# Expert weights on two queues: ScalarE issues the two down units of the next expert, SyncE the four up units

### What does this kernel compute?

```
hcat = xblk @ w_up[e] + b_up[e]                      # 1024 x 2048
x_glu = minimum(hcat[:, 0::2], 7); x_lin = clip(hcat[:, 1::2], -7, 7)
act = x_glu * sigmoid(1.702 * x_glu) * (x_lin + 1.0)
y = act @ w_down[e] + b_down[e]                      # 1024 x 1024
out[token] += gate * y
```

### What was edited?

In the loop's rounds SyncE leaves out D4 and D5 (`BY_SCALAR` names the units 2 and 3 whose places they take). ScalarE issues both in its step, behind the copy of the second bank, which has waited for U3. For this its loop over steps becomes a loop over rounds for experts 4 to 19 with the issues, a second loop over rounds without them for experts 20 to 27, three steps in straight code and the last step as before. It loads three step counts from `n_steps` at the beginning of the block where it loaded one.

```diff
         RING_UNIT = LAST - PLACES
+        BY_SCALAR = (2, 3)
...
             with sp.Fori(0, rounds - 4) as q:
                 for j in range(ROUND * UNITS):
-                    reload(q, j)
+                    if j % UNITS not in BY_SCALAR:
+                        reload(q, j)
...
-        def act_step(act, i, last=False):
+        def act_step(act, i, last=False, r=None):
 
             act.wait_ge(first_mm, i + 1)
             act.activation(up_rows[:, 0, :], U[0][:, :], ACT.Copy).then_inc(up_out, 1)
             act.wait_ge(unit_mm, i * UNITS + 4)
             act.activation(up_rows[:, 1, :], U[1][:, :], ACT.Copy).then_inc(up_out, 1)
+            if r is not None:
+                for released in BY_SCALAR:
+                    load(act, PLACES + r * UNITS + released, (i + 1) % N_EXPERTS)
             for b in range(2):
...
-            last = last_step(act)
-            with act.Fori(ROUND, last) as i:
-                act_step(act, i)
+            early, final, last = early_round(act), last_round(act), last_step(act)
+            with act.Fori(1, early) as q:
+                for r in range(ROUND):
+                    act_step(act, q * ROUND + r, r=r)
+            with act.Fori(early, final) as q:
+                for r in range(ROUND):
+                    act_step(act, q * ROUND + r)
+            for r in range(ROUND - 1):
+                act_step(act, final * ROUND + r)
             act_step(act, last, True)
```

### What did one profiled run look like?

One profiled execution on the slowest core, in us unless ns is written; L12 is line 12 of the kernel. 1 busy time (PEld: TensorE's weight loads), 2 busy tenths in 40 slices (PEclk: granted clock), 3 DMA queues, 4 the chain that ended last, 5 costly groups with the idle time before them and its releaser, 6 DMA issues.

```text
span 1685.3 us, 23251 instructions
## 1 busy us (share of the span) xinstructions
PE 1643.6 (98%) x9533; PEld 1027.9 (61%) x9533; DVE 684.4 (41%) x1228; ACT 593.8 (35%) x864; POOL 57.3 (3%) x37
## 2 busy tenths in 40 slices
PE   8999999989999999999999999999999999999998
PEld 8999853333333333333333333349999989988887
DVE  4776641212121212121212121234498675668654
ACT  5655321111111111111111111135464787466643
POOL 0000000000000000000000000000100033000210
PEclk9999999999999999999999999999999999999999
DMA  8556899999999999999999999986556654455552
GB/s 269 201 200 221 304 420 420 430 416 430 430 432 431 431 432 431 431 431 432 429 431 430 430 431 430 431 319 191 174 174 220 188 169 151 168 183 186 197 189 88
DMA packets 145733, 539.45 MB, mean 320 GB/s; under 512 B 8226, under 2 KB 102878, under 8 KB 120702
## 3 DMA queue, kind: packets, MB, share of 16 engines
q1 hardware_dynamic: 143310, 534.20, 80.1%
q10 hardware_dynamic: 2352, 4.23, 0.9%
HBM read 537.33 MB, written 1.08 MB: 319 GB/s over the span
## 4 chain that ended last, share of the span: by engine, by line
PE 64%; DMA 12%; DVE 2%; ACT 1%; issue 1%; SPq 0%
PE bank L1501 17%; PE bank L1536 9%; PE bank L175 7%; PE bank L177 7%; PE bank L176 7%; DMA expert_weights<-in_expert_w_up_dram 6%; DMA expert_weights_late<-in_expert_w_up_dram 6%; PE bank L2451 5%; PE bank L1476 2%; PE bank L1457 2%; PE bank L2453 2%; PE bank L1521 2%; PE bank L1465 1%; ACT back_w_hi L119 1%; DVE back_w_lo L123 0%
## 5 line engine op out<-in xcount | busy, mean ns | idle before, releaser
L1394 DVE TENSOR_TENSOR pre_act<-bank,bias_now 128x512 f32<-128x512 f32 x64 | 44.0, 688 | 648.4 <-PE bank L1521 648.4
L123 DVE TENSOR_TENSOR back_w_lo<-raw_weights,back_w_hi 128x2048 fp32r<-128x2048 f32 x90 | 206.1, 2292 | 115.7 <-ACT back_w_hi L119 115.7
L1501 PE MATMUL bank<-expert_weights_late,x_gathered 128*64 128x512 f32 x1008 | 222.3, 593 | 9.1 <-DMA expert_weights_late<-in_expert_w_up_dram 9.1
L175 PE MATMUL bank<-u_hi,back_w_hi 128*128 128x256 f32 x704 | 201.0, 285 | 0.0
L176 PE MATMUL bank<-u_lo,back_w_hi 128*128 128x256 f32 x704 | 199.1, 283 | 0.0
L177 PE MATMUL bank<-u_hi,back_w_lo 128*128 128x256 f32 x704 | 199.1, 283 | 0.0
L119 ACT ACTIVATE back_w_hi<-raw_weights 128x2048 fp32r<-128x2048 f32 x90 | 170.2, 1894 | 53.2 <-PE bank L177 53.2
L1501 PE MATMUL bank<-expert_weights,x_gathered 128*64 128x512 f32 x752 | 166.7, 593 | 7.8 <-DMA expert_weights<-in_expert_w_up_dram 7.8
L1501 PEld LDWEIGHTS bank<-expert_weights_late,x_gathered 128*64 128x64 f32 x1008 | 71.4, 137 | 156.5 <-issue 135.0
L1315 ACT ACTIVATE pre_act<-bank 128x512 f32<-128x512 f32 x32 | 19.1, 597 | 393.5 <-PE bank L1501 379.8
L175 PEld LDWEIGHTS bank<-u_hi,back_w_hi 128*128 128x128 f32 x704 | 135.0, 192 | 2.5 <-issue 2.3
(11 more groups left out here) (422 smaller groups left out, 2576.7 us busy)
## 6 DMA issues: line engine op xcount, KB each, us to landing
expert_weights_late<-in_expert_w_up_dram SPq DMA_DIRECT2D x63, 2048.0 KB, 23.6
expert_weights<-in_expert_w_up_dram SPq DMA_DIRECT2D x47, 2048.0 KB, 23.9
expert_weights_late<-in_expert_w_down_dram SPq DMA_DIRECT2D x31, 2048.0 KB, 27.4
raw_weights<-in_w_in_dram SPq DMA_DIRECT2D x55, 1024.0 KB, 5.4
expert_weights<-in_expert_w_down_dram SPq DMA_DIRECT2D x22, 2048.0 KB, 27.8
raw_weights<-in_expert_w_up_dram SPq DMA_DIRECT2D x15, 2048.0 KB, 22.5
raw_weights<-in_w_up_dram SPq DMA_DIRECT2D x22, 1024.0 KB, 5.1
raw_weights<-in_expert_w_down_dram SPq DMA_DIRECT2D x8, 2048.0 KB, 26.6
```

What stands on the lines that cost most here:

```text
L123: dve.tensor_tensor(self.w_lo[:, s, 0:size], self.s.raw[:, s, 0:size], self.w_hi[:, s, 0:size].bitcast(FP32), ALU.subtract).then_inc(self. ...
L175: pe.matmul(out, lhsT=ah, rhs=bh, start=start, stop=False, skip_group_check=shared)
L1394: dve.tensor_tensor(both.rearrange("p g k n -> p (g k) n").rearrange("p a (h n) -> p a h n", h=2), TB[b][:, :].rearrange("p (a h n) -> p a ...
L1501: m = pe.matmul(up_out_rows(b, half), lhsT=xg[:, 2 * u + a, :], rhs=w[:, a, b, half, :, :], start=(first and a == 0), stop=(last and a == 1))
```

### How fast was the old version?

| | |
|---|---|
| Median of three runs | 1691.65 us (1688.84 to 1691.92) |
| The profiled execution | 1687.05 us, of it 1685.3 us from the first to the last instruction (the span) |
| Granted TensorE clock over the span | 0.997 |
| Busy share of the span | PE 98%, PEld 61%, DVE 41%, ACT 35%, POOL 3% |
| Chain of work that ended last, by engine | PE 64%, DMA 12%, DVE 2%, ACT 1% |

### What was expected?

Weight transfers on full DMA engines were taken to bound the expert stage, 4.86 us a unit. The terms 0 + 0 + 0 + 3.7 us on 1691.65 gave about 1695.4 us, range 1689 to 1700.

### What happened to the run time?

Eight runs of the changed kernel have a median of 1695.28 us (1692.51 to 1698.24), eight of the kernel before beside them 1691.79 us (1687.67 to 1692.72). The profiled execution has a span of 1693.3 us at a granted clock of 0.991. That is 8.0 us more than before, but 2.7 of it came up ahead of the loop: U1 of expert 5, the last load of the first block, is issued at 343.25 us where it was 340.51. From 300 to 310 us, in code that the change leaves as it was, the granted clock is 0.73 in this profile and 1.00 in that of before.

A forecast was written before the change was run, and what follows sets the result against it.

The forecast's parts named there:

- rivals of slower and of faster engines: Expert stage: two queues slow the engines (1703 us, chance 0.10) or speed them up (1688 us or less, chance 0.06).
- Issue time: Loop: two issues of 0.33 us an expert move from SP to ACT without making the tanh late; cost 0.
- ACT's other code: Block's beginning: ACT loads three counts instead of one, but is needed only 14 us later; cost 0.
- The order of arrival: Loop: D4 and D5 overtake, so U3 lands two units (9.7 us) later in the order; costs nothing inside the loop.
- The rival without overtaking: Loop: down units overtake not at all or by under 1.3 units; loss 0, 1691.65 us, chance 0.30.
- the room: Loop's end: U0 of expert 22 could be issued 6.3 us later than before without the engines standing still.
- Leaving the loop: Loop's end: U0 of expert 22 is asked for too late and the engines stand still; loss 3.7 us.
- The first down loads come later: Loop's beginning: D4 of expert 5 is issued at about 360.7 instead of 357.30, still in time; cost 0.
- Is it given back?: Experts behind the loop: TensorE's room shrinks from 15.7 to 9.7 us, transfers bind the end again; the 3.7 us stay.
- The sum: Whole kernel: terms 0 + 0 + 0 + 3.7 us added to 1691.65, about 1695.4 us, slower by 0.22%.

The follow-up runs named there:

- late_exit: Kernel before, one queue, with U0 of expert 22 asked for three units of TensorE's work later: 1694.45 us against 1688.43, ratio 1.0034.
- half_rounds: Changed kernel with ScalarE issuing D4 and D5 only in each round's first two experts, SyncE in the last two: ratio 1.0011 to the kernel before.
- act_code: Changed kernel's ScalarE code without the two loads, SyncE issuing all six units: 1687.68 us against 1688.05 for the kernel before.
- one_down: Changed kernel with ScalarE issuing only D5 and SyncE keeping D4: 1688.37 us against 1688.43 for the kernel before.
- late_one_queue: Kernel before, one queue, with SyncE issuing D4 only when U3 is done, together with D5: ratio 1.0006 to the kernel before.
- changed_timed: Changed kernel unaltered, timed again beside another version on the same chip: 1693.57 us, ratio 1.0034 to the kernel before (1687.99).
- changed_again: Changed kernel unaltered, run once more for a second profile: one run, no ratio given.

### Why was the prediction right, and where it was off?

**The rate.** The rivals of slower and of faster engines fell: 431 GB/s from 700 to 800 us, before and after. The Trainium skill, "DMA: Bandwidth & Descriptors", section "Issuing engines are not separate DMA queues", has it so for the rate. The granted clock is not the cause either: over the span it is lower in the changed kernel's eight runs (0.990 to 0.993) than in those of the kernel before (0.994 to 0.998), but late_exit loses as much at 0.993 to 0.998, and half_rounds a third of it at 0.992 to 0.993.

**Issue time, ACT's other code.** 0 and 0, as predicted: the tanh's wait of 1.13 us is unchanged (31.3 us over 34 of them in the loop's part, 31.2 before), and act_code is level with the kernel before.

**The order of arrival.** Predicted two units of overtaking, 9.7 us. D4 and D5 of expert 20 land 13.7 and 22.8 us after their issue, ahead of U3. TensorE caught up 3.5 experts earlier, where about four were predicted. The rival without overtaking fell with it; one_down, with one unit, stays in the room as that rival's condition said (below 1.3 units).

**Leaving the loop.** The mechanism is shown by late_exit, one_down and half_rounds: in all ten profiles the loss is, to 0.4 us, the shift less 6.3, and nothing below that. For the gap alone this is nearly arithmetic, since U0 lands 7.6 to 7.8 us after its issue whenever it is asked for behind the landing; that the gap stays in the time is what late_exit shows. The size was predicted at 3.7. Between the two landings the three profiles of the changed kernel lose 3.0, 4.2 and 4.4, mean 3.9. But the middle stretch, which holds it, takes 739.8 in their mean and 734.7 in that of before, act_code, late_one_queue and one_down: **5.1 us**. And the rate from 820 to 840 us, 311 in place of 433, is (433 - 311) x 20 / 431 = 5.7 us of the engines' time. So the term was too small by about 1.4: more was lost than the gap between the two landings. By landings the rest lies close by. One of the five units behind U0 of expert 22 comes 0.9 to 1.3 us out of step in each of the three profiles, and in the first also U1 of expert 21, just ahead, by 1.1; with these the loss is 5.2 to 5.4 us in all three. That the dry engines make such a unit late is not shown: one_down has one too, 1.0 us late, and lost nothing at U0.

**The first down loads come later.** Predicted 0; this term was mis-sized too. The start takes 37.1 us in the mean of the five profiles in which D4 of expert 5 is asked for behind U3 (35.9 to 38.1), and 35.6 in that of the five in which it is behind U2 (34.9 to 36.6): **1.5 us**, though the two spreads overlap. Not all of it is the later request. The clock's dip at 300 us, in four of the first five profiles and in one of the others, goes with a lower rate from 350 to 360 us: 334 to 378 GB/s, and 398 to 418 without the dip. From 360 to 380 us the two groups part cleanly: 388 to 400 GB/s behind U3 (400 in half_rounds, which has no dip), 416 to 421 behind U2 (419 in late_exit, which has one). The means differ by 23.4, which is 23.4 x 20 / 431 = **1.1 us** of the engines' time.

Both numbers of the reckoning were off, the lead and the bound. D4 was to be asked for 4.0 us ahead of U3's landing (360.7 to 364.7); it was 2.6 to 3.5 us, but for the first profile, in which U3 itself landed late. And I called a unit in time if it is asked for 2.6 us ahead of the landing before it, from a unit that found the engines free. By landings D4 came 2.8 us late with 2.6 us of lead (changed_timed), 2.7 with 2.7 (late_one_queue), 1.3 with 2.8 (changed_again) and 1.8 with 3.5 (half_rounds). The issues of U3 and D4 of expert 5 in half_rounds, at 354.24 and 361.18:

```profile
expert_weights<-in_expert_w_up_dram SPq DMA_DIRECT2D x1, 2048.0 KB, 10.4
expert_weights<-in_expert_w_down_dram ACTq DMA_DIRECT2D x1, 2048.0 KB, 10.1
```

At the loop's end 3.1 and 3.5 (half_rounds, one_down) cost nothing between landings, and in act_code D4 lands 1.5 us late with 7.4 us of lead. So these rows give no lead that is surely enough. Part of the delay came back within the start's seven units.

**Is it given back?** Predicted no, and so it was, but by a step with the wrong sign. I let TensorE's room shrink from 15.7 to 9.7 us. Behind the loop TensorE works off its lateness until it meets the transfers again. It is now 14.8 us later at U3 of expert 20 (817.30 to 802.50), and the transfers only 8.6 us later at U0 of expert 22 (830.79 + 7.6 to 815.98 + 13.8). So it has 6.2 us more to work off, not less, and meets them later. Its waits for transfers from 840 to 1130 us, first those of before (us in total, times, longest):

```profile
PE bank L1501 <- DMA expert_weights<-in_expert_w_up_dram: 3.0, 3, 1.2
PE bank L1501 <- DMA expert_weights_late<-in_expert_w_up_dram: 2.5, 3, 1.2
PE bank L1501 <- DMA raw_weights<-in_expert_w_up_dram: 1.1, 1, 1.1
```

And of the changed kernel:

```profile
PE bank L1512 <- DMA expert_weights_late<-in_expert_w_up_dram: 2.1, 3, 1.2
...
PE bank L1512 <- DMA expert_weights<-in_expert_w_up_dram: 0.2, 1, 0.2
```

6.6 us of waits became 2.3. The transfers still bind the end, so the loss stays, but with little to spare. The last transfer of expert weights in the changed kernel's chain:

```profile
1084.12 34.57 DMA expert_weights_late<-in_expert_w_up_dram
```

**The sum.** Start 1.5, middle 5.1, tail -1.3 (below): 5.3 us from profiles, against 5.6 timed and 3.7 predicted, which lies just below the interval of 3.9 to 7.1. Two terms were too small, and the tail, with the other sign, was not foreseen. That the predicted time lies 0.1 us from the median measured is luck: the median of the kernel before, on which it was built, moves by some us from one set of runs to the next (1691.65, 1691.79, 1687.99).

### What carries over to other kernels?

Where the DMA engines are full, a second queue adds no rate but changes the order of arrival, since the shorter queue gets as many turns as the longer. Here it carried what is needed last; a kernel that puts on it what is needed first was not tried. The order costs nothing while requests stand waiting and is paid where they run out, so look at a loop's beginning and end for the request with the least lead, and compare that lead with how far the new order moves the work that releases it. A lead once lost comes back only as fast as the engine gains on the transfers.

### What did the hardware show that was not expected?

The engines missed more time around the late request than its own gap: the changed kernel lost 3.0 to 4.4 us between the two landings with 5.7 us of the engines' time missing, and half_rounds nothing between landings with its rate already at 387.

The tail differs by 1.3 us in two groups without overlap: 559.4 to 559.6 us in the five profiles of kernels in which ScalarE issues both down units, 560.7 to 560.9 in the other five. It goes with the granted clock behind the experts: 0.67 from 1134 to 1139 us before, a mean between TensorE's levels of 1.2 and 2.4 GHz, and 0.66 to 0.81 there in the other four of its group; 1.00 in the stretch that answers to it in all five of the first. Ahead of it PE was busy for 2.90 of 5 us in both, first before, then after:

```profile
1129.00:1134.00 5.00, 2.90 (x16) 1.81 (x15) 4.96 (x5) 3.47 (x8) 0.00 (x0) 0.99 0.13 40
1138.00:1143.00 5.00, 2.90 (x15) 1.60 (x14) 4.96 (x5) 3.19 (x7) 0.00 (x0) 1.00 0.19 61
```

Why the clock falls in one group and not in the other, no run here tells.
